# Two of four token tiles of x given feature-major and scaled with turned row factors

**Profile.** How to read it: one execution, slowest core, us unless ns; L and a number is a source line. 1 busy time by engine, 2 the same in 40 slices (tenths; PEclk the granted TensorE clock), 3 DMA queues, 4 the chain that set the end, 5 groups by cost and what they waited for, 6 DMA issues and landing times.

```text
span 951.0 us, 13748 instructions
## 1 busy us (share of the span) xinstructions
PE 946.6 (100%) x5013; PEld 840.5 (88%) x5013; DVE 733.0 (77%) x1133; ACT 543.8 (57%) x850; POOL 352.6 (37%) x247
## 2 busy tenths in 40 slices
PE   9999999999999999999999999999999999999998
PEld 7888888888989988988988888898998989999887
DVE  6878987688897686686688566896776867984896
ACT  6877645465447556546563422595775957874341
POOL 0200834456327137146020081362613526202920
PEclk9999999999999999999999999999999999999999
DMA  8624222144532631532354334706033150538512
GB/s 300 232 88 134 90 88 83 50 134 133 167 89 66 176 104 53 152 113 68 119 197 168 126 111 158 230 29 205 1 119 113 33 155 1 177 117 299 205 44 89
DMA packets 103110, 119.31 MB, mean 125 GB/s; under 512 B 4772, under 2 KB 80136, under 8 KB 102028
## 3 DMA queue, kind: packets, MB, share of 16 engines
q1 hardware_dynamic: 103036, 118.53, 38.5%
q10 hardware_dynamic: 16, 0.00, 0.0%
HBM read 106.45 MB, written 12.07 MB: 125 GB/s over the span
## 4 chain that ended last, share of the span: by engine, by line
PE 99%; DVE 0%; ACT 0%; issue 0%; POOL 0%; POOLq 0%; DVEq 0%; ACTq 0%
PE proj L835 41%; PE proj L1215 12%; PE proj L1352 9%; PE att L1373 7%; PE proj L1373 5%; PE att L1463 3%; PE proj L1411 3%; PE proj L1006 2%; PE att L1179 1%; PE att L1197 1%; PE att L1121 1%; PE att L1411 1%; PE att L1143 1%; PE att L1187 1%; PE proj L1306 1%; PE att L1167 1%
## 5 line engine op out<-in xcount | busy, mean ns | idle before, releaser
L835 PE MATMUL proj<-hT_hi,w_hi 128*128 128x512 f32 x264 | 104.1, 394 | 0.0
L835 PE MATMUL proj<-hT_hi,w_lo 128*128 128x512 f32 x264 | 103.1, 391 | 0.0
L835 PE MATMUL proj<-hT_lo,w_hi 128*128 128x512 f32 x264 | 102.9, 390 | 0.0
L2271 DVE TENSOR_TENSOR w_lo<-w_raw,w_hi 128x2048 fp32r<-128x2048 f32 x25 | 60.9, 2435 | 42.9 <-ACT w_hi L1513 40.8
L1513 ACT ACTIVATE w_hi<-w_raw 128x2048 fp32r<-128x2048 f32 x24 | 45.9, 1914 | 56.6 <-PE proj L835 55.1
L835 PE MATMUL proj<-y_hi,w_hi 128*128 128x512 f32 x192 | 75.2, 392 | 0.0
L835 PE MATMUL proj<-y_hi,w_lo 128*128 128x512 f32 x192 | 74.8, 390 | 0.0
L835 PE MATMUL proj<-y_lo,w_hi 128*128 128x512 f32 x192 | 74.7, 389 | 0.0
L3214 POOL TENSOR_TENSOR w_raw<-merged,w_raw 128x384 f32<-128x384 f32 x32 | 39.1, 1255 | 53.7 <-DVE w_lo L2620 30.9
L835 PEld LDWEIGHTS proj<-hT_hi,w_lo 128*128 128x128 f32 x264 | 49.5, 188 | 10.6
L835 PEld LDWEIGHTS proj<-hT_lo,w_hi 128*128 128x128 f32 x264 | 49.6, 188 | 9.9
(11 more groups left out here) (611 smaller groups left out, 3125.0 us busy)
## 6 DMA issues: line engine op xcount, KB each, us to landing
w_raw<-w_in_in SPq DMA_DIRECT2D x36, 512.0 KB, 4.6
w_raw<-w_in_in SPq DMA_DIRECT2D x56, 256.0 KB, 3.8
w_raw<-w_branch_in SPq DMA_DIRECT2D x12, 1024.0 KB, 5.3
merged<-w_in_in SPq DMA_DIRECT2D x38, 256.0 KB, 3.7
merged<-w_in_in SPq DMA_DIRECT2D x18, 512.0 KB, 5.7
w_raw<-w_mem_kv_in SPq DMA_DIRECT2D x10, 512.0 KB, 6.2
yF<-x_in SPq DMA_DIRECT2D x8, 512.0 KB, 10.2
w_raw<-w_in_in SPq DMA_DIRECT2D x4, 1024.0 KB, 5.2
```

Source lines behind the costliest of these rows:

```text
L835: ins = mm(ps, lhs[a](k, k0), rhs[b](k, k0), start=(first and k == 0 and j == 0), stop=(last and k == KH - 1 and j == 2))
L2271: V.tensor_tensor(w_lo[:, kh, :, 0:n], w_raw[:, kh, :, 0:n], w_hi[:, kh, :, 0:n].bitcast(F32), ALU.subtract).then_inc(w_lo_done, 1)
```

**Starting point.**

| | us |
|---|---|
| median of 3 runs | 953.12 (953.08 to 953.37) |
| the profiled execution, its own time | 952.89 |
| its span in the profile | 951.0 |
| PE busy in the span | 946.6 (100%) |
| DVE busy | 733.0 (77%) |
| ACT busy | 543.8 (57%) |
| POOL busy | 352.6 (37%) |
| granted TensorE clock | 1.000 of full speed |

**Task.**

```python
def rms_norm(x, g):
    x32 = x.astype(jnp.float32)
    y = x32 * lax.rsqrt(jnp.mean(x32 * x32, axis=-1, keepdims=True) + EPS)
    return (y * g.astype(jnp.float32)).astype(x.dtype)

h = rms_norm(x, norm_g[l])
proj = h @ w_in[l]
(qk_a, v_a, if_a, o_a, z_a, q_b, k_b, v_b, z_b, qi, ki, wi,
 q_m, z_m, gate) = jnp.split(proj, cuts, axis=-1)
...
mem_h = rms_norm(mem, mem_norm_g[l])
kv_m = mem_h @ w_mem_kv[l]
...
x = x + merged @ w_out[l]
```

**Change tried.** The host gives tokens 0 to 255 of x a second time with features on partitions (`x_late`, [128, 8, 256]) and the gain as columns (`norm_cols`). Token tiles 2 and 3 go the old way, now first. For tiles 0 and 1, which are still loaded with tokens on partitions for their sums of squares, VectorE writes each tile's row factor over a 128x128 tile (`x_factor`), and TensorE turns these two tiles, so that one PSUM tile holds the factors of 256 tokens along its free axis on every partition. VectorE then multiplies each of the eight contraction tiles of `xT_late` by its gain column and by the factors (`late_scale`), ScalarE copies it to `hT_hi` (`late_high`), and VectorE subtracts for `hT_lo` (`late_low`). `xT_late` lies in the memory of `hT_lo`. The narrow product waits for one contraction tile at a time. `half_tile(n)` gives tile and half of a turn, and `products` takes per-tile waits.

```diff
--- before.py
+++ after.py
@@ -21,7 +21,7 @@
 MEM = 256
 MT = MEM // P
 CONV = 4
-X_TILES = (1, 2, 3, 0)
+X_TILES = (2, 3, 0, 1)
 TURN_BANK = (0, 1, 0, 1, 2, 3, 0, 1, 2, 3, 0, 1)
 PIECES = ((0, 0, 1), (0, 1, 2), (0, 2, 3), (0, 3, 4), (1, 0, 2), (1, 2, 4), (0, 0, 2), (0, 2, 4))
 LAST_PIECES = {3: 16, 5: 16, 7: 32}
@@ -156,7 +156,7 @@
 
 def hybrid_block(nc, x, mem, positions, norm_g, mem_norm_g, w_in, conv_w, conv_b, mlstm_gate_b,
                  mlstm_norm_g, dsa_q_norm_g, dsa_k_norm_g, mem_q_norm_g, mem_k_norm_g,
-                 w_mem_kv, w_branch, w_out, inv_freq, pos_cols, w_idx2, out):
+                 w_mem_kv, w_branch, w_out, inv_freq, pos_cols, x_late, norm_cols, w_idx2, out):
     ctx = ExitStack()
     with ctx:
         def sb(name, shape, dt=F32):
@@ -168,6 +168,7 @@
 
         hT_hi = sb("hT_hi", [P, KT, S], F32R)
         hT_lo = sb("hT_lo", [P, KT, S], F32R)
+        hT_lo_at = nc.sbuf_base - 4 * KT * S
         w_raw = sb("w_raw", [P, 2, KH, S])
         w_hi = sb("w_hi", [P, 2, KH, S], F32R)
         w_hi_at = nc.sbuf_base - 4 * 2 * KH * S
@@ -214,6 +215,9 @@
         memg_col = cols[:, 0:KT]
         x_sc = arena[:, 2 * D:4 * D].rearrange("p (b n) -> p b n", b=2)
         junk = arena[:, 4 * D:5 * D]
+        xT_late = nc.alloc_sbuf_tensor_at("xT_late", [P, KT, S], F32, offset=hT_lo_at)[:, :, 0:HALF_T]
+        x_rep = arena[:, D + P:D + 3 * P].rearrange("p (t n) -> p t n", t=2)
+        g_col = arena[:, D + 3 * P:D + 3 * P + KT]
         idx2_raw = arena[:, 8 * D - KT * I_COLS:8 * D].rearrange("p (k n) -> p k n", k=KT)
         vec_rows = arena[0:92, 5 * D:5 * D + P]
         gain_rows = arena[:, 7 * D + P:7 * D + 3 * P]
@@ -576,6 +580,7 @@
             with nc.allow_non_contiguous_dma(reason="a few columns of vectors"):
                 sp.dma_start(pos_i, pos_cols).then_inc(ang_landed, 16)
                 sp.dma_start(invf, inv_freq.partition_broadcast(P)).then_inc(ang_landed, 16)
+                sp.dma_start(g_col, norm_cols).then_inc(ang_landed, 16)
             load_kv_half(0, KV_PANEL[1], 1, 1)
             load_x(X_TILES[:2])
             load_kv_half(1, KV_PANEL[2], 2, 0)
@@ -585,6 +590,9 @@
             load_x(X_TILES[3:])
             with nc.allow_non_contiguous_dma(reason="a few columns of vectors"):
                 sp.dma_start(idx2_raw, w_idx2).then_inc(idx2_landed, 16)
+                for half in range(2):
+                    sp.dma_start(xT_late[:, half * KH:(half + 1) * KH, :], x_late[:, half * KH:(half + 1) * KH, :])\
+                        .then_inc(memg_landed, 16)
                 sp.dma_start(vec_rows[0:64, :], conv_w[0].rearrange("j (b n) -> (j b) n", n=P)).then_inc(vec_landed, 16)
                 sp.dma_start(vec_rows[64:80, :], conv_b[0].rearrange("(b n) -> b n", n=P)).then_inc(vec_landed, 16)
                 sp.dma_start(vec_rows[80:88, :], mlstm_norm_g[0].rearrange("h (b n) -> (h b) n", n=P)).then_inc(vec_landed, 16)
@@ -897,14 +905,21 @@
                                [:, (half * 4 + k) * P:(half * 4 + k + 1) * P], ident[:, :])
                 ins.then_inc(x_turned, 1)
 
+            def turn_factors():
+
+                pe.wait_ge(xT_lo, 6)
+                for j in range(2):
+                    pe.wait_ge(x_scaled, j + 3)
+                    turn(att[3][:, j * P:(j + 1) * P], x_rep[:, j, :], ident[:, :]).then_inc(x_turned, 1)
+
             def vector_transposes():
                 pe.wait_ge(vec_landed, 16 * 5)
-                pe.wait_ge(xT_lo, 9)
+                pe.wait_ge(xT_lo, 8)
                 turn(att[2][:, 0:92], vec_rows, ident[0:92, 0:92]).then_inc(vec_cols, 1)
 
             def ki_transposes():
                 pe.wait_ge(bank_empty[NARROW_BANK], 2)
-                pe.wait_ge(xT_lo, 10)
+                pe.wait_ge(xT_lo, 16)
                 for t in range(TT):
                     ins = turn(att[3][:, t * I_COLS:(t + 1) * I_COLS], kiF[:, t * P:(t + 1) * P],
                                ident[0:I_COLS, 0:I_COLS])
@@ -912,7 +927,7 @@
 
             def gates_to_rows():
                 pe.wait_ge(gate_steps, 1)
-                pe.wait_ge(xT_lo, 12)
+                pe.wait_ge(xT_lo, 8)
                 for kind in range(2):
                     for t in range(TT):
                         ins = turn(att[kind][0:A_HEADS, t * P:(t + 1) * P],
@@ -1048,17 +1063,16 @@
             first_products(1, 0, 4, 6, (w_first_hi, 5), (w_first_lo, 6))
             first_products(1, 0, 6, 8, (w_hi_done, 4), (w_lo_done, 4)).then_inc(proj_done[2], 1)
             first_products(1, 1, 4, 8).then_inc(proj_done[3], 1)
-            kv_panel(2, {1: some(turn_tile, 4, 6), 2.5: some(turn_tile, 6, 8), 3: some(turn_tile, 8, 10),
-                         3.5: some(turn_tile, 10, 12)}, (7, 8))
+            kv_panel(2, {1: some(turn_tile, 4, 6), 2: some(turn_tile, 6, 8), 2.5: [turn_factors]}, (7, 8))
             vector_transposes()
 
             pe.wait_ge(idx2_lo_done, 1)
             pe.wait_ge(bank_empty[NARROW_BANK], 1)
             for kh in range(2):
-                pe.wait_ge(xT_lo, 11 + kh)
                 ins = products(banks[NARROW_BANK][0:I_COLS, :],
                                [lambda k, k0, w=w: w[:, k0 + k, :] for w in (idx2_hi, idx2_lo)],
-                               all_tokens(hT)(kh), kh * KH, kh == 0, kh == 1)
+                               all_tokens(hT)(kh), kh * KH, kh == 0, kh == 1,
+                               [[(xT_lo, 8 + kh * KH + k + 1)] for k in range(KH)])
             ins.then_inc(proj_done[NARROW_BANK], 1)
 
             idx_mid = {(1, 0): [ki_transposes], (1, 1): [gates_to_rows],
@@ -1553,6 +1567,10 @@
                 A_(hT_hi[:, half * 4:half * 4 + 4, c * P:(c + 1) * P],
                    att[TURN_BANK[n]][:, :].rearrange("p (k n) -> p k n", k=4), ACT.Copy).then_inc(xT_hi, 1)
 
+            def late_high(k):
+                act.wait_ge(x_scaled, k + 5)
+                A_(hT_hi[:, k, 0:HALF_T], xT_late[:, k, :], ACT.Copy).then_inc(xT_hi, 1)
+
             def piece_high(j):
                 kh, k0, k1 = PIECES[j]
                 if j in LAST_PIECES:
@@ -1594,7 +1612,7 @@
                         .then_inc(bank_empty[b], 1)
                 else:
                     if i == 2 and m == 0:
-                        act.wait_ge(x_turned, 12)
+                        act.wait_ge(x_turned, 8)
                     A_(vm[:, m, (i - 2) * 512:(i - 1) * 512], banks[b][:, :], ACT.Copy, scale=xrs[:, m:m + 1])\
                         .then_inc(bank_empty[b], 1)
 
@@ -1634,11 +1652,11 @@
             high(7)
             act.wait_ge(idx2_landed, 16)
             A_(idx2_hi, idx2_raw, ACT.Copy).then_inc(idx2_hi_done, 1)
-            high(8)
-            high(9)
-            high(10)
-            high(11)
+            for k in range(KH):
+                late_high(k)
             split_hi(IDX_PANEL, 0, 4, 512)
+            for k in range(KH, KT):
+                late_high(k)
             kv_evac(2, 0)
             split_hi(IDX_PANEL, 1, 4, 512, (1, 2))
             for n in range(4):
@@ -2289,10 +2307,22 @@
                 dve.wait_ge(x_rstd, i + 1)
                 if i == MT:
                     dve.wait_ge(g_landed, 16)
-                if i >= MT + 2:
-                    dve.wait_ge(x_turned, 2 * (i - 1))
                 V.scalar_tensor_tensor(x_sc[:, i % 2, :], x_in[:, X_TILES[i - MT]], xrs[:, i:i + 1], g_row,
                                        ALU.mult, ALU.mult).then_inc(x_scaled, 1)
+
+            def x_factor(i):
+                dve.wait_ge(x_rstd, i + 1)
+                V.tensor_scalar(x_rep[:, i - MT - 2, :], ident[:, :], 0.0, xrs[:, i:i + 1], ALU.mult, ALU.add)\
+                    .then_inc(x_scaled, 1)
+
+            def late_scale(k):
+                V.scalar_tensor_tensor(xT_late[:, k, :], xT_late[:, k, :], g_col[:, k:k + 1], att[3][:, 0:HALF_T],
+                                       ALU.mult, ALU.mult).then_inc(x_scaled, 1)
+
+            def late_low(k):
+                dve.wait_ge(xT_hi, k + 5)
+                V.tensor_tensor(hT_lo[:, k, 0:HALF_T], xT_late[:, k, :], hT_hi[:, k, 0:HALF_T].bitcast(F32),
+                                ALU.subtract).then_inc(xT_lo, 1)
 
             def mem_low(n):
 
@@ -2358,7 +2388,7 @@
             mem_low(3)
             piece_low(6)
             piece_low(7)
-            dve.wait_ge(ang_landed, 16 * 2)
+            dve.wait_ge(ang_landed, 16 * 3)
             then(V.tensor_copy(pos_f, pos_i))
             ang3 = ang.rearrange("p (t n) -> p t n", t=TT)
             then(V.tensor_tensor(ang3, invf.unsqueeze(1).to_broadcast([P, TT, 64]),
@@ -2381,20 +2411,24 @@
             x_scale(2)
             x_scale(3)
             variance(4)
+            dve.wait_ge(ident_set, 1)
+            x_factor(4)
             half_low(1, 2, 2)
             variance(5)
-            x_scale(4)
             low(4)
             low(5)
-            x_scale(5)
             low(6)
+            x_factor(5)
             low(7)
             dve.wait_ge(idx2_hi_done, 1)
```

(16 more changed lines are left out.)

**Effect.** New time over old: 1.0012, so close to no change.

| | before | changed |
|---|---|---|
| median, us | 953.19 (952.92 to 953.79, 22 runs) | 954.51 (953.83 to 955.82, 22 runs) |
| ratio to before | | 1.0012, 95% interval 1.0007 to 1.0018 |
| profiled execution, own time / span, us | 952.89 / 951.0 | 954.61 / 952.8 |
| PE busy, us | 946.6 | 945.4 |
| DVE busy, us | 733.0 | 735.3 |

The changed kernel is slower by 1.32 us between the medians, 0.14%, inside the bound of 0.2% and yet clear of the scatter, as the ratio's interval leaves 1 out. TensorE works 1.2 us less and the end comes later.

A forecast was written before the change was run, and what follows sets the result against it. TensorE, never idle here, was taken to bound the kernel: 1.4 us of saved turns is used up by waits of about 2.7 us, leaving the narrow turn 1.3 us late. Forecast 954.4 us, range 952.0 to 957.0.

The forecast's parts named there:

- Only TensorE's own work or a new wait moves the end: From value panel's products to index panel TensorE never idles; only its own work or a wait newly ahead moves the end.
- The saved turns are worth 1.4 us: On TensorE, sixteen turns of x dropped (1.6 us), two added (0.2 us): it alone would end 1.4 us earlier.
- The copy of the narrow result has no slack: ScalarE's copy ends within 0.1 us of the narrow result's turn at 50.61; its queue from 44.79 is nearly full.
- Small pieces cost ScalarE and VectorE more: Late tiles: eight copies and eight subtractions on 128x256 replace four large each, plus eight scalings, about 0.42 us for one.
- When things happen: First scaling 39 us, evacuation 46.0 instead of 44.79, VectorE's index split about 46.5 to 48.8, narrow turn 51.9 instead of 50.6.
- The wait ahead of the index panel, 1.0 us, lies inside the delay of the narrow copy: TensorE wants VectorE's first index split at 47.8, it ends at 48.8; this 1.0 us adds nothing to the 1.3 us delay.
- The extra 1 MB may add some tenths: Extra x loaded ahead of the index weights may add some tenths of a us if it lands after 39 us.
- The other side: VectorE overlaps small steps better or late copies end by 44.8: no wait added, saved turns stand whole, 951.7 us.

**Why the prediction was right.**

The forecast was 954.4 us, no change beyond 0.2%, with a chance of 0.37 for slower; 954.51 us was measured, 1.32 us above before (ratio 1.0012, interval 1.0007 to 1.0018). The main cause: the change saves TensorE 1.36 us of turns, but ScalarE and VectorE come out of the last two token tiles late, and TensorE loses 2.72 us between the start of the narrow product and the turn of its result, of which 0.96 us and 1.32 us show as idle time, the first ahead of the index panel and the second ahead of that turn. The copy of the narrow result came 1.38 us later than before (19.46 us and not 18.08 behind the first eight turns of x, which lie ahead of nearly all that the change touches; the absolute start scatters). Most of that is ScalarE's order, in which a whole 1.9 us split of index weights stands between the fourth and the fifth small copy: with only this split cut into four pieces between the copies, the copy of the narrow result came 0.96 us earlier and the kernel took 953.73 us. The other 0.42 us was not taken apart; that it comes from the smaller pieces and the added scalings is likely and not shown. With ScalarE's order alone repaired (four squares moved back, and a 1.9 us split of index weights cut into pieces put between the small copies), the changed kernel took 951.66 us, 0.9984 of before (0.9975 to 0.9993), and TensorE waited nowhere in this stretch.

Step by step:

- **Only TensorE's own work or a new wait moves the end.** Right. The profile before has PE busy through the whole stretch. From the turn of the gates on (the eight turns three microseconds behind that of the narrow result), both kernels run the same 897.3 us (span less the start of these turns: 951.0 - 53.72 and 952.8 - 55.53), so what was lost in this stretch stood at the end in full.
- **The saved turns are worth 1.4 us** (sixteen turns at 0.79 us for eight, less 0.2 us for the two turns of row factors). Right in size: TensorE came to the narrow product 1.36 us earlier, counted from the first turns of x. Both terms were too small, and it is luck that they cancel. The product behind a group of turns is followed by the next one after 0.31 us and not after 0.23, so that eight turns cost 0.87 us (41.38 to 42.48, less one product of 0.23) and the two turns of factors 0.40 us (38.17 to 38.80, less 0.23); two groups of eight less the two turns make 1.34 us.
- **The copy of the narrow result has no slack.** Right. In the kernel before it ended at 50.54 us and TensorE's turn of it started at 50.61. Four squares of the memory's keys, 2.2 us of ready work (48.97 to 51.18 in the changed kernel), stand ahead of it on ScalarE. With these squares moved behind it, the kernel before took 953.16 us against 953.17, as there the copy had come just in time, and the changed one 952.71 us instead of 954.51. The Trainium skill, "PSUM — Partial Sum Buffer", section "Engine vs sequencer instructions", says that the queues of ScalarE, VectorE and GpSimd are strictly first in, first out. The trace agrees: the copy started at 51.75 right behind the work in front of it, though the narrow product's last matmul had started at 48.06.
- **Small pieces cost ScalarE and VectorE more,** about 0.42 us for one on either engine. Right. Copies of 128x512 took 604 ns each and those of 128x256 415 ns; the small subtractions took 421 ns, and eight scalings of 475 ns stand where two of 128x1024 (1284 ns each) stood. The pieces follow each other more closely than these durations say: a scaling and a subtraction came every 0.73 us. The Trainium skill, "VectorE: DVE Perf Modes", section "The TRN2 errata — SBUF-src ops pay a fixed extra latency per instruction", says that VectorE and ScalarE operations that read SBUF run slower by a fixed cost per instruction. The trace agrees: the split of index weights, SBUF to SBUF, took 1.90 us whole and 0.62 us for each piece where it was cut in four. The copies of the two sizes above don't single that out, as the larger ones read PSUM and the smaller ones SBUF.
- **When things happen.** The forecast times, and what was measured less the 0.41 us by which the first turns of x came later in this execution (32.29 against 31.88): first scaling 39 and 39.2, evacuation 46.0 and 46.2, VectorE's index split from 46.5 to 48.8 and 46.7 to 48.9, turn of the narrow result 51.9 and 52.0. What had to be followed for this was the order in which ScalarE takes its copies and the split of index weights.
- **The wait ahead of the index panel, 1.0 us, lies inside the delay of the narrow copy.** Right: it measured 0.96 us, and the total lost was 2.72 us, where the sum had 2.7. With sixteen useless turns put back that wait went away, the later one shrank from 1.32 to 0.80 us and the time stayed (954.56 us), so there it cost nothing beyond the later one. Once the four squares are out of the way it does cost: repairing it too took the kernel from 952.71 to 951.66 us. With the split of index weights in pieces and the squares left in place, the wait ahead of the index panel went and the later one stayed at 1.30 us, where the theory had it shrink to 1.0: that run alone doesn't tell one wait inside the other from two that add up.
- **The extra 1 MB may add some tenths.** It added nothing that can be seen. With only the loads and the tile order of the change the kernel before took 953.20 us against 953.22, though the first half of the index weights was issued at 33.1 us and not at 28.6.
- **The other side** was put at 951.7 us, should no wait be added. The changed kernel with both waits mended took 951.66.

Not settled: the start of the stretch scatters between executions by over 1 us (first turns of x at 31.88 to 33.04 in eight profiled ones), and with the squares moved the changed kernel's median fell by 0.5 us more than the stretch itself explains. The waits, and the times counted from the first turns of x, rest on one profiled execution of each kernel.

**What to carry to other kernels.**

Where one engine is busy from end to end, work taken off it counts only if whatever it needs next is ready that much earlier; look up, for each thing that it waits on next, how late the engine that makes it is free. Work that is ready but not urgent, standing in an in-order queue ahead of something that the busy engine needs, is harmless until the queue slips, so put it behind before the queue gets longer. When a large operation stands between small ones that another engine trades with step by step, cut it to the size of the gaps; the cut has its price, here 2.1 us of ScalarE's time from start to next start where the whole took 1.8.

**What the runs showed of the hardware.**

The issue right behind the added 1 MB, which is written in runs of 1 KB, was slow. Timeline of SP in the kernel before, 24 to 36 us:

```profile
...
24.92 0.57 SPq L588 DMA_DIRECT2D arena<-conv_w_in  x1
...
28.64 6.43 SPq L531 DMA_DIRECT2D w_raw<-w_in_in  x2
...
```

Timeline of SP in the changed kernel, 24 to 36 us:

```profile
...
25.48 0.98 SPq L594 DMA_DIRECT2D xT_late<-x_late_in  x2
26.51 3.69 SPq L596 DMA_DIRECT2D arena<-conv_w_in  x1
...
33.10 2.67 SPq L535 DMA_DIRECT2D w_raw<-w_in_in  x2
...
```

The issue of a 32 KB load took 3.69 us where it took 0.57 before (4.37 us in the kernel with the loads alone). Whether the size of the runs does it or the amount still on its way, no run here shows. The small loads behind it and the first half of the index weights were issued over 4 us late. The lines with x2 hold two issues and the time between them: the second half of the index weights, which waits for its buffer, was issued at 34.71 before and at 35.39 here, 0.7 us later. The first half, issued at 33.10 with a median of 7.1 us to landing, came in at about 40 us by that estimate, and ScalarE took it up at 42.46, so nothing waited.
